# Ten column sums of the modulation: blocks of 32 transposed and added on VectorE, and both gates taken through DRAM

### What does this kernel compute?

```python
c_act = jax.nn.silu(c)
mod = c_act @ w_ada[l] + b_ada[l]
shift1, scale1, gate1, shift2, scale2, gate2 = jnp.split(mod, 6, axis=-1)
h = modulate(rms_norm(x, norm1_gain[l]), shift1, scale1)
proj = h @ w_in[l]
...
merged = (jax.nn.sigmoid(ga) * (y_attn @ w_branch_attn[l])
          + jax.nn.sigmoid(gb) * (y_gla @ w_branch_gla[l]))
x = x + gate1[:, None, :] * (merged @ w_out[l])
h2 = modulate(rms_norm(x, norm2_gain[l]), shift2, scale2)
x = x + gate2[:, None, :] * conv_ffn(h2, w_ffn_up[l], ffn_conv_w[l], ffn_conv_b[l], w_ffn_down[l])
```

### What was edited?

In all ten sums VectorE now transposes the 128x1024 accumulator in blocks of 32x32 and adds the 32 blocks' columns, which leaves 128x32 values. TensorE multiplies a 128x32 `fold` matrix (the identity's four 32-column blocks added) with four strided 8-column slices of these. All ten results now lie by feature along partitions. The two gates are written from there to DRAM, one element per descriptor, in two halves each, and read back as rows broadcast to all partitions. The bias is added before that, so that the broadcast bias loads and VectorE's additions of 2x512 columns are gone. `block_out(0)` moves from step 33 to step 41.

```diff
+            def gate_away(e, gate, half):
+                sp.wait_ge(mod_ready, e + 1)
+                cols = mod[:, MOD_TILE[e]:MOD_TILE[e] + ADA_COLS]
+                sp.dma_start(gate_rows(gate, half).rearrange("(j p) -> p j", p=P), cols,
+                             allow_slow_non_contiguous=True).then_inc(gate_out, 16)
+            def gate_back(gate, half, dst, done):
+                sp.wait_ge(gate_out, 16 * (2 * gate + half + 1))
+                row = gate_rows(gate, half).unsqueeze(0).broadcast_to([P, ADA_W])
+                sp.dma_start(dst[:, half * ADA_W:(half + 1) * ADA_W], row).then_inc(done, 16)
...
                 for k in range(8):
+                    if i >= 2 and k == 0:
+                        gate_away(E_GATE1 + i - 2, 0, i - 2)
+                    if i >= 2 and k == 4:
+                        gate_back(0, i - 2, gate1, gate1_in)
                     load(Run(first + 12), k, wbg_u[k][:, :, n0:n0 + NB])
                     load_mod(3 + i, 8 + k)
-                if i == 0:
-                    sp.wait_ge(yg_ready, 4)
-                    gate_bias(gate1[:], 2 * KT).then_inc(gate1_in, 16)
...
+                    if d in (GATE2_ROW, GATE2_ROW + 24):
+                        gate_away(E_GATE2 + d // 50, 1, d // 50)
+                    if d in (GATE2_ROW + 4, GATE2_ROW + 28):
+                        gate_back(1, d // 50, gate2, gate2_in)
...
-            def take_gate(e, dst, half, banks):
-                dve.wait_ge(mod_red, e + 1)
-                lo_cols, hi_cols = (slice(half * ADA_W + n * NB, half * ADA_W + (n + 1) * NB) for n in range(2))
-                own(TT(dst[:, lo_cols], banks[0], dst[:, lo_cols], ALU.add))
-                TT(dst[:, hi_cols], banks[1], dst[:, hi_cols], ALU.add).then_inc(mod_ready, 1)
+            def fold_rows(e, sums=acc):
+                dve.wait_ge(ada_done, (e + 1) * KT)
+                own(dve.transpose(TURNED[e][:], sums[:]))
+                by_block = TURNED[e][:].rearrange("p (b c) -> p b c", c=QB)
+                dve.tensor_reduce(sums[:, 0:QB], by_block, AX.X, ALU.add).then_inc(folded, 1)
...
-                pe.wait_ge(ada_done, (e + 1) * KT)
+                pe.wait_ge(folded, e + 1)
                 if e:
                     pe.wait_ge(mod_ready, e)
-                for j in range(ADA_COLS):
-                    f = mm(dst[:, j:j + 1], acc[:, j * P:(j + 1) * P], ones[:, 0:1], True, True)
+                by_quarter = sums[:, 0:QB].rearrange("p (j i) -> p i j", i=P // QB)
+                for i in range(P // QB):
+                    f = mm(dst[i * QB:(i + 1) * QB, 0:ADA_COLS], fold, by_quarter[:, i], True, True)
                 f.then_inc(mod_red, 1)
...
-            def spread_mod(e, sums, banks):
-                pe.wait_ge(ada_done, (e + 1) * KT)
-                pe.wait_ge(mod_ready, e)
-                mm(banks[0], ones[:], sums[:, 0:NB], True, True)
-                mm(banks[1], ones[:], sums[:, NB:2 * NB], True, True).then_inc(mod_red, 1)
```

More of the change, by code:

```diff
@@ L75 @@
 GATE2_FIRST = 12
+GATE2_ROW = 34
 def one_hot_distances():
@@ L151, in layer @@
     ga_shift = nc.dram_tensor("ga_of_shift", (D,), F32, kind="Internal").ap()
+    gate_dram = nc.dram_tensor("gate_rows", (2, D), F32, kind="Internal").ap()
     ga_dram = nc.dram_tensor("ga_before_shift", (4, P, 2, NB), F32, kind="Internal").ap()
@@ L254, in layer @@
     acc_dn = sb("acc_dn", 192, [P, ADA_W])
+    turned_qk = sb("turned_qk", 44, [P, ADA_W])
+    turned_gv = sb("turned_gv", 125, [P, ADA_W])
+    turned_gr = sb("turned_gr", 104, [P, ADA_W])
+    turned_merge = sb("turned_merge", 132, [P, ADA_W])
+    turned_last = sb("turned_last", 116, [P, ADA_W])
+    turned_out = sb("turned_out", 96, [P, ADA_W])
+    turned_dn = sb("turned_dn", 44, [P, ADA_W])
+    TURNED = (turned_qk, turned_gv, turned_gr, turned_merge, turned_merge, turned_merge, turned_last, turned_out,
+              turned_dn, turned_dn)
     ident = sb("ident", 204, [P, P])
@@ L284, in layer @@
     modp = b4[:, 0:ADA_COLS]
-    modp7 = psum[:, 1, 0:ADA_COLS]
     rs_b = psum[:, 0, 0:T]
@@ L290, in layer @@
     V_BADA = vec[:, 0, 0:96]
+    QB = 32
+    fold = vec[:, 0, 96:96 + QB]
     V_G1 = vec[:, 0, 96:112]
@@ L311, in layer @@
         mod_red = sem("mod_red")
+        fold_ready, folded = sem("fold_ready"), sem("folded")
         mod_ready = sem("mod_ready")
@@ L346, in layer @@
         mrg_ready, m_tr, mhi_done, m_done = sem("mrg_ready"), sem("m_tr"), sem("mhi_done"), sem("m_done")
-        gate1_in, gate2_in = sem("gate1_in"), sem("gate2_in")
+        gate_out, gate1_in, gate2_in = sem("gate_out"), sem("gate1_in"), sem("gate2_in")
         x_back = [sem(f"x_back{b}") for b in range(4)]
@@ L415, in store, with gate_rows @@
                 sp.dma_start(out_t[:, t, b * NB:(b + 1) * NB], outs[:, b, t]).then_inc(stored, 16)
-            def gate_bias(dst, tile):
-                return sp.dma_start(dst, b_ada[:, tile * P:tile * P + D].broadcast_to([P, D]))
+            def gate_rows(gate, half):
+                return gate_dram[gate, half * ADA_W:(half + 1) * ADA_W]
+            def gate_away(e, gate, half):
[7 more added lines that the diff above has]
+                sp.dma_start(dst[:, half * ADA_W:(half + 1) * ADA_W], row).then_inc(done, 16)
             sp.dma_start(vrows[112:128, 0, :], rows(c[0], P)).then_inc(c_in, 16)
@@ L521, in _ @@
                         sp.wait_ge(used, U_DOWN)
-                        gate_bias(gate2[:], 5 * KT).then_inc(gate2_in, 16)
+                    d = b * DOWN_UNITS + k
+                    if d in (GATE2_ROW, GATE2_ROW + 24):
+                        gate_away(E_GATE2 + d // 50, 1, d // 50)
+                    if d in (GATE2_ROW + 4, GATE2_ROW + 28):
+                        gate_back(1, d // 50, gate2, gate2_in)
                     if n is not None:
                         load_mod(E_GATE2 + n // KT, n % KT, ada_dn)
-                    if k == (18 if b == 1 else 8) and b:
+                    if k == (21 if b == 1 else 8) and b:
                         store(b - 1, 0)
@@ L983, in times_c, with take_mod @@
                     STT(out=to[:], in0=tiles[:, a.slot(k)], scalar=cc, in1=to[:], op0=ALU.mult, op1=ALU.add).then_inc(ada_done, 1)
-            def take_mod(e):
+            def take_mod(e, sums=modp):
                 dve.wait_ge(mod_red, e + 1)
                 m = slice(MOD_TILE[e], MOD_TILE[e] + ADA_COLS)
-                TT(mod[:, m], modp, V_BADA[:, m], ALU.add).then_inc(mod_ready, 1)
+                TT(mod[:, m], sums, V_BADA[:, m], ALU.add).then_inc(mod_ready, 1)
             def take_ga_col(e):
@@ L1103, in _ @@
             TT(wgl_lo[:], wgl[:], wgl_hi[:].bitcast(F32), ALU.subtract).then_inc(wgl_ready, 1)
+            dve.tensor_reduce(fold, ident[:].rearrange("p (g c) -> p c g", c=QB), AX.X, ALU.add).then_inc(fold_ready, 1)
             for k in range(47, 55):
@@ L1189, in _ @@
                     soft_scores(0)
+                    fold_rows(0)
                 lo(u, 8)
@@ L1231, in _ @@
                     decayed(0)
+                    fold_rows(1)
                 lo(u, 10)
@@ L1256, in _ @@
                 lo(u, 9)
+                if n == GH - 1:
+                    fold_rows(2)
                 lo(u, 10)
@@ L1305, in _ @@
                         times_c(a, 8 + k, 8 + k)
+                    if k == 8:
+                        fold_rows(3 + i)
                 dve.wait_ge(used, first + 20)
@@ L1312, in _ @@
                 lo(Run(first + 12), 8 + AHEAD - 1)
[L1313 to L1317, removed]
+                take_mod(3 + i)
             a = Run(KT * 7)
@@ L1334, in _ @@
                         own(STT(out=a2[:, 0:8], in0=mod[:, 4 * KT:4 * KT + 8], scalar=1.0, in1=V_G2[:, 0:8], op0=ALU.add, op1=ALU.mult))
+                    if b == 2 and k == 9:
+                        fold_rows(7)
                 dve.wait_ge(x_back[b], 16)
-                dve.wait_ge(mod_ready, 6)
+                dve.wait_ge(gate1_in, 16 * 2)
                 if b < 3:
@@ L1360, in _ @@
             f.then_inc(diag2_done, 1)
-            dve.wait_ge(mod_red, 8)
-            TT(mod[:, 72:80], modp7, V_BADA[:, 72:80], ALU.add).then_inc(mod_ready, 1)
+            take_mod(7, psum[:, 1, 0:ADA_COLS])
             dve.wait_ge(mod_ready, 8)
@@ L1433, in block_out @@
                 cols = slice(b * NB, (b + 1) * NB)
-                dve.wait_ge(mod_ready, E_GATE2 + 1 + b // 2)
+                dve.wait_ge(gate2_in, 16 * (1 + b // 2))
                 for t in range(2):
@@ L1447, in _ @@
                     times_c(Run(KT * E_GATE2), n, n % KT, acc_dn, n % KT == 0, ada_dn)
+                if d == GATE2_FIRST + KT - 1:
+                    fold_rows(E_GATE2, acc_dn)
                 if d == 28:
-                    dve.wait_ge(gate2_in, 16)
-                    take_gate(E_GATE2, gate2, 0, (psum[:, 0], psum[:, 1]))
-                if d == 33:
+                    take_mod(E_GATE2, psum[:, 0, 0:ADA_COLS])
+                if d == 41:
                     block_out(0)
```

(19 more changed lines are left out.)

### What did one profiled run look like?

The page is one execution under the profiler, slowest core; times in us unless marked ns, Lnnn a source line. Parts: engine busy times, 40 slices in busy tenths (PEclk is TensorE's granted clock), DMA queues, the critical chain, the costliest instruction groups (busy, mean ns, idle before and its releaser), DMA issues.

```text
span 1620.8 us, 24137 instructions
## 1 busy us (share of the span) xinstructions
PE 1593.1 (98%) x8995; PEld 1386.0 (86%) x8995; DVE 1180.9 (73%) x1291; ACT 814.8 (50%) x975; POOL 32.5 (2%) x36
## 2 busy tenths in 40 slices
PE   6999999999999999999999999999999999999998
PEld 5778989987899888888888888888888888888887
DVE  5898647679877788889776767766666666789453
ACT  6454463376667544344345555555555555433332
POOL 0000001000013100000000000000000000000000
PEclk9999999999999999999999999999999999999999
DMA  9999788667766899989994666666566666899663
GB/s 344 356 376 364 242 269 288 195 214 250 264 197 220 255 362 358 355 302 390 317 322 142 187 196 187 182 193 194 182 184 193 184 190 191 329 368 331 202 206 111
DMA packets 197882, 412.89 MB, mean 255 GB/s; under 512 B 16882, under 2 KB 21534, under 8 KB 197294
## 3 DMA queue, kind: packets, MB, share of 16 engines
q1 hardware_dynamic: 190848, 408.02, 74.4%
q10 hardware_dynamic: 6958, 3.83, 1.0%
HBM read 406.28 MB, written 5.26 MB: 254 GB/s over the span
## 4 chain that ended last, share of the span: by engine, by line
PE 90%; DMA 3%; DVE 3%; ACT 2%; issue 1%; SPq 0%; POOLq 0%; POOL 0%; ACTq 0%; DVEq 0%
PE ps L1465 89%; DMA early<-in_w_ada 2%; ACT w_hi L594 1%; DMA stage<-in_w_in 1%; DVE w_lo L972 1%; DVE colacc L1023 1%; ACT hr L632 0%; ACT h L925 0%; PE ps L1629 0%; PE ps L1836 0%; PE ps L1733 0%; DVE xr L1372 0%; PE ps L1866 0%; DVE acc L983 0%; PE ps L1730 0%
## 5 line engine op out<-in xcount | busy, mean ns | idle before, releaser
L594 ACT ACTIVATE w_hi<-stage 128x1024 fp32r<-128x1024 f32 x528 | 551.4, 1058 | 721.0 <-PE ps L1465 646.4
L972 DVE TENSOR_TENSOR w_lo<-stage,w_hi 128x1024 fp32r<-128x1024 f32 x528 | 646.3, 1234 | 342.8 <-ACT w_hi L594 342.0
L1465 PE MATMUL ps<-h,w_hi 128*128 128x512 f32 x1408 | 336.8, 391 | 1.7 <-ACT w_hi L594 1.6
L1465 PEld LDWEIGHTS ps<-h,w_hi 128*128 128x128 f32 x1408 | 258.4, 188 | 53.0 <-ACT w_hi L594 2.4
L1465 PE MATMUL ps<-h_hi,w_hi 128*128 128x256 f32 x672 | 194.7, 290 | 0.0
L1465 PE MATMUL ps<-h_lo,w_hi 128*128 128x256 f32 x672 | 191.5, 285 | 0.0
L1465 PE MATMUL ps<-h_hi,w_lo 128*128 128x256 f32 x672 | 191.4, 285 | 0.0
L1465 PEld LDWEIGHTS ps<-h,w_lo 128*128 128x128 f32 x1408 | 180.5, 191 | 6.9
L1465 PE MATMUL ps<-h,w_lo 128*128 128x256 f32 x1408 | 182.6, 283 | 0.0
L1465 PE MATMUL ps<-w_hi,h_hi 128*128 128x512 f32 (+1 forms) x416 | 164.2, 395 | 1.1 <-DVE w_lo L972 0.7
L1465 PE MATMUL ps<-w_lo,h_hi 128*128 128x512 f32 (+1 forms) x416 | 159.5, 383 | 0.0
(11 more groups left out here) (253 smaller groups left out, 1797.0 us busy)
## 6 DMA issues: line engine op xcount, KB each, us to landing
stage<-in_w_in SPq DMA_DIRECT2D x184, 512.0 KB, 4.7
stage<-in_w_ffn_up SPq DMA_DIRECT2D x176, 512.0 KB, 3.7
ada<-in_w_ada SPq DMA_DIRECT2D x96, 512.0 KB, 7.2
stage<-in_w_ffn_down SPq DMA_DIRECT2D x88, 512.0 KB, 5.0
early<-in_w_ada SPq DMA_DIRECT2D x64, 512.0 KB, 7.2
ada<-in_w_in SPq DMA_DIRECT2D x32, 512.0 KB, 4.5
stage<-in_w_branch_gla SPq DMA_DIRECT2D x32, 512.0 KB, 8.0
stage<-in_w_out SPq DMA_DIRECT2D x32, 512.0 KB, 5.5
```

Source lines behind the costliest of these rows:

```text
L594: act.activation(w_hi[:, u.slot(k)], stage[:, u.slot(k)], ACT.Copy).then_inc(hi_done, 1)
L972: TT(w_lo[:, u.slot(k)], stage[:, u.slot(k)], w_hi[:, u.slot(k)].bitcast(F32), ALU.subtract).then_inc(lo_done, 1)
L1465: return pe.matmul(out, lhsT, rhs, start=start, stop=stop, skip_group_check=True)
```

### How fast was the old version?

| what | value |
|---|---|
| time, median of 3 runs | 1624.8 us (1623.31 to 1629.61) |
| the profiled execution: span | 1620.8 us |
| PE busy | 1593.1 us (98%) |
| PE weight loads busy | 1386.0 us (86%) |
| DVE busy | 1180.9 us (73%) |
| ACT busy | 814.8 us (50%) |
| chain that ended last, PE's share | 90% |
| DMA engines' busy share, merge (550 to 785 us) | 0.94 to 0.96 |
| DMA engines' busy share, up-projection (902 to 1300 us) | 0.62 |
| TensorE's granted clock from 320 us on | 1.00 |

### Faster or slower?

New time over old: 1.0063, so slower.

| | before | changed |
|---|---|---|
| time, median of 9 runs | 1624.87 us (1623.31 to 1629.61) | 1637.02 us (1631.15 to 1640.92) |
| ratio | | 1.0063, 95% interval 1.0045 to 1.0080 |
| the profiled execution: span | 1620.8 us | 1630.8 us |
| PE busy | 1593.1 us | 1585.2 us |
| DVE busy | 1180.9 us | 1198.4 us |

The kernel became slower by 12.2 us between the medians; the interval of the ratio says 0.45% to 0.80%. The profiled executions are 10.0 us apart.

A forecast was written before the change was run, and what follows sets the result against it. The prediction took TensorE to bound the kernel, busy 1593.1 of 1620.8 us. From 1624.8 us it took off 11.1 for TensorE and added 3.8 for VectorE and DMA: 1617.5 us, range 1610 to 1626.

The forecast's parts named there:

- the DMA term: Four gate writes of 1024 single elements, two in the merge: about 6.5 us each, counted as 1 us there.
- The way to the slower side: Both merge writes delay weight loads and SyncE's landing wait 5 us each; folds cost 7 us in VectorE waits: 1631 us.
- the whole slower side: Chance 0.14 that the whole kernel gets slower, against 0.43 within 0.5% and 0.43 faster by over 0.5%.
- TensorE's saving: Shorter folds in ten sums: nine save 1.1 to 1.35 us each, about 10.8; the one before the up-projection 0.3.
- VectorE's 24 us: Ten sums each add a transpose and a reduction of 1.2 us each on VectorE, off the path save at two places.
- the 2.8 us set against them: VectorE work on the path: 1.8 us in the last recurrence stage, about 1 us at the first down-projection sum.

### Why was the prediction wrong?

The prediction was 1617.5 us with a range of 1610 to 1626; measured were 1637.0. The main cause of the outcome is the way of the gates through DRAM one element at a time. With only the shape of these four writes changed, from 8 pieces of 512 bytes to 1024 single elements, a version of the kernel with folds went from 1616.7 to 1633.9 us, 17.2 us. The kernel before took 1624.9, the changed kernel 1637.0.

- **The step that failed was the DMA term: "I count 1 us there".** The prediction sized a write of 1024 elements by the landing time of one of 2048 (12.9 us), halved it to 6.5, and put only 1 us of it into the sum. It measured 13.0 us to landing. The larger error was to price the delay of the write instead of what it takes from the others. During it the DMA engines showed a busy share of 1.10 while moving 75 GB/s, where the weights otherwise came at 395 GB/s; the two slices of 5 us lack 2.6 MB, 6.6 us of transfer, in a stage that loads weights almost without a pause. TensorE's waits for late weights (`w_lo`) rose from 0.7 to 9.3 us. Four element writes of 4 KB into the kernel before, waited for by nobody, cost 7.9 us; the same 16 KB in 512-byte pieces cost 0.3 us.
- **The way to the slower side was named, with the wrong weights.** It was 5 us for each of the two writes in the merge and 7 us of waits for VectorE, 1631 us in all, and the prediction gave the whole slower side 0.14. The writes alone cost 18.1 us in the kernel with folds; VectorE's folds cost 1.0 us. SyncE's wait for the landing, which that path names, is not in the changed kernel's trace. From 1631.7, with the writes and nothing read back, to the changed kernel's 1637.0 are 5.3 us, with overlapping intervals of the ratios; moving gate 1's read back later did not win them back (1639.4 us).
- **TensorE's saving was right in kind and counted too small.** Forecast were 1.1 to 1.35 us a sum, from records 64 columns wide. Measured: 0.031 us a record, 0.25 us a sum, so 1.6 us saved, 16 us in all instead of 11.1. Not all of it came off the end, as the prediction had assumed it nearly would. Without the way through DRAM (and without the modulation part of the gates) the kernel took 1613.6 us, 12.2 under before. That part would have landed in the forecast range.
- **VectorE's 24 us are off the path, as forecast, and the 2.8 us set against them were too many.** All ten transposes and reductions, added unused to the kernel before, cost 1.0 us with a ratio of 0.9998. Where TensorE waits for them and nothing goes through DRAM, it stands 0.2 us for the reductions. With the element writes that wait is 3.1 us in the changed kernel, where VectorE's additions into `acc` stand 10.5 us for late tiles of `w_ada`; in the kernel before they stand 0.4 us in all.
- **Gains and costs did not add.** The prediction subtracted one and added the other. The element writes cost 7.9 us in the kernel before, 9.5 with unused folds beside them, but 18.1 where TensorE also had its shorter sums. There the last three merge turns, without the writes, had shrunk from 172.1 to 168.1 us, and from 680 to 760 us the loads ran at 357 GB/s instead of 340. With the writes TensorE stood 0.01 us in this stretch in the kernel before and 5.8 us in the one with folds. Neither VectorE's work for the folds nor its nearness behind the writes explains it (with the merge's writes 12 us earlier the kernel took 1634.0 us). The likely reading is that a faster TensorE left less slack in which the DMA engines could catch up; that was inferred by exclusion and not tested by itself.
- **The clock added a part.** In the profile of the changed kernel the granted clock of TensorE falls to 0.50, the lower of its two levels (1.2 and 2.4 GHz), three times after 320 us, each time after TensorE had stood. By an estimate from the granted clock each fall costs 1.7 us: it is 0.69 and 0.89 in the two stretches of 4 us from 760 us, and 4 x 0.31 + 4 x 0.11 = 1.7. The kernel before has none there, but one more of them earlier, so that the net is 3.4 of the 10.0 us between the profiles. The nine executions say the same: the four at a mean clock of 0.995 or 0.996 took 1631.2 to 1634.7 us, the five at 0.990 to 0.993 took 1637.0 to 1640.9. By an estimate from the mean clocks, a median of 0.993 against the 0.996 of the kernel before in its later executions, 0.003 x 1637 = 5 of the 12.2 us went with the clock. It is no rival to the writes: each fall followed a stop, and the same estimate takes only 3 of the 17.2 us from the pair that differs in the writes' shape alone (0.995 and 0.993).

The Trainium skill says the same of the pieces: "DMA: Bandwidth & Descriptors", section "Rules for kernel authors", has a non-contiguous last dimension become one descriptor per element. The trace agrees: packets under 512 bytes rise by 4193 where 4 x 1024 elements are written. The same page's section "Issuing engines are not separate DMA queues" says that DMAs issued by ScalarE, SyncE or GpSimd run on the same 16 DMA engines. The runs agree in part: issued on ScalarE's queue, with nobody waiting, the writes still cost the kernel before 4.5 us, against 7.9 on SyncE's, with overlapping intervals.

### What carries over to other kernels?

Price a small scattered DMA by the bytes that its neighbours do not move meanwhile, in a kernel that streams weights, and not by its own size or landing time; turn the data on TensorE first (four turns of about 0.3 us here, with a copy by VectorE after each) so that it leaves in long pieces. With that, and with writes and reads placed where the issuing engine does not stand for them, the whole change gains: 1616.7 us against 1624.6, ratio 0.9955 (0.9938 to 0.9972). A DMA queue that also feeds the pipeline should not wait for a late result: with the same pieces, but SyncE standing 19.8 us in all for four copies, the kernel took 1626.8 us. Those two differ in the places of the writes, of the reads and of three output blocks, and the 10 us were not divided further. A part of the change, the folds for the six sums that need no DMA, took 1619.8 us, ratio 0.9960 (0.9947 to 0.9974), and is the simpler gain.

### What did the runs show of the hardware that was not expected?

- A DMA of 4 KB in 1024 pieces held down 16 busy DMA engines from 395 to 75 and 197 GB/s for two slices of 5 us, while their busy share read 1.10 and 0.82. The share alone would not have shown it; share and GB/s together do.
- The landing time of such a write did not follow its size: 13.0 us (10.0 to 14.8, four writes) for 1024 elements and 12.9 us for 2048. The larger one stands in another stage, so this is no comparison under the same load.
- A float32 product leaves two records. With 8 columns against a 32-column weight each takes 0.031 us of TensorE's busy time, with 1 column against a 128-column weight 0.115 us. Fewer columns did not make it cheap. The weight load may set the price: in the kernel before, the loads of the one-column sums are busy 11.4 us for 96, the products 11.0 us. No run here separates the two.
